# The first slot of a hybrid encoder kernel: x rows and constants asked for behind w_in, first products in one piece, tiles 2 and 3 normalised in step 0

## Chip, cores and metric

The kernel runs on all 8 cores of one Trainium2 chip, each core with one batch row of the prompt and four of the 32 sample sequences; no core talks to another. The metric is the device time in microseconds of the slowest core. All times of the trace are microseconds from the start of a core's span.

## The reference, cut to what matters

One encoder layer. What the change touches is the first projection: rows of x are normalised, multiplied with w_in, and split into queries, keys, values and pooling channels.

```python
h = rmsnorm(x, g_mix_pre)
z = h @ w_in                     # (tokens, 1280): q 512 | k 128 | v 128 | u 512
a = sink_attention(q, k, v, rel_bias, sinks)   # window of 3 chunks of 64
m = multiscale_pool(u)                         # windows 2, 4, 8, 16
x = x + rmsnorm(concat(a, m) @ w_out)
x = x + rmsnorm(swiglu(rmsnorm(x)))
x = x + sigmoid(x @ w_ple_gate) * (p @ w_ple)
```

A core computes this for 2048 prompt tokens and 64 sample tokens. Outputs also hold the last rows of k, v and u.

## The kernel before

Tokens are cut into 17 tiles: 16 of 128 prompt rows and one of 64 sample rows. Two tiles make a slot, whose transposed normalised rows are in `hT[slot % 2]`. The first stage walks the slots in steps (`STEPS`, four to a slot): step n scores attention chunk n, and spread over it are the products of the next slot (`proj`), the pooling and the output projection of earlier slots. After it six groups of tiles go through the feed-forward layers and the last gate. Each engine has its own instruction list in program order, written out by hand in the functions `tensor` (PE), `scalar` (ACT), `vector` (DVE), `gpsimd` (POOL) and `sync` (SP), and they meet in semaphores. An engine does its list strictly in order, so an instruction that waits holds back all behind it on that engine.

The start, before step 0, is what the change touches:

- **Loads.** `w_in` is loaded by four transfers on POOL's queue into `wA`, slab kp holding the rows of two contraction blocks (semaphores `ld_wA[0]` to `ld_wA[3]`). SP asks for x rows of tiles 0 to 3 (`xn_load`, tiles `xe`), waits for the last slab, and asks for tiles 4 to 6 and some constants. ACT asks for small constants, among them the permutation `j2`, writes the small bias table `rsb` to a scratch in memory, waits until it is written, and reads it back spread out as `Hk` and `Hks`. POOL asks for the cached keys `ckb` behind its first four reciprocal roots.
- **Normalising a tile.** ACT squares and sums the rows (`row_squares`), POOL makes the reciprocal root (`rstd`, two small instructions), DVE scales the rows into `hb` (`first_rows`), PE transposes (`norm_transposes`), and DVE multiplies by the gain into `hT` (`norm_cols`). All waits between these are semaphores.
- **Slot 0.** `first_slot(kp)` adds slab kp's part to all products of slot 0, in five banks of keys, queries and u and one of v, so that PE can start when the first slab is there. After the last slab the banks are read: keys and queries by ACT (`qk_copy`), u by DVE (`u_copy`), v by ACT.
- **Bias.** Two matmuls of `j2` with `Hk` turn the bias table into score layout in banks 0 and 1, DVE copies them to `bias`, and two small memsets follow (`d_zero`), for which `scores(0)` waits; `scores(0)` writes the same two banks.
- **Banks.** Products that are read once take the next of a ring of banks (`ring`), and `P.take` waits until the bank's last reader is done.

## Time and profile before

| | us |
|---|---|
| median of 3 runs | 806.57 |
| lowest and highest | 806.07 and 807.82 |
| the profiled execution's own time | 807.5 |
| its span on the slowest core (core 3) | 805.7 |
| spans of the eight cores | 799.3 to 805.7 |

The profile is one execution; its spans are the time between a core's first and last instruction. Each engine has a row of busy time, PEclk is the clock granted to TensorE as a share of full speed (1.0 is 2.4 GHz, 0.5 is 1.2 GHz), and DMA shares are of the core's 16 DMA engines. Rows of a timeline give start, duration, engine, line, operation, the tiles written and read, a count, and in brackets the idle time before it and what ended it. PE's rows often overlap by a tenth or two, since matmuls are pipelined. PE counts an f32 matmul as two passes, so L786 stands with x4 for two instructions.

### The profile page before, as it was taken

Reading aid. Unit: us, or ns where it says so; the run is one execution under the profiler, and the core shown is the slowest. Engines: PE = TensorE matmul, PEld = TensorE weight load, DVE = VectorE, ACT = ScalarE, POOL = GpSimd, SP = SyncE. Lnnn points to the kernel's source line nnn. Section 1 sums busy time; section 2 is a strip of 40 time slices with the busy share of each in tenths; the row PEclk is TensorE's granted clock in tenths of the full one; section 3 lists DMA queues with packets and bytes.
Section 4 is the critical chain, followed back from the end, with each engine's and each line's share of the span. In section 5 each row is a group of like instructions: output and inputs, shape, how many; then the busy total and the mean of one; then the engine's idle time right before and its main releaser. Section 6 shows DMA issues by size and latency. Waiting matters only on the chain.

```text
span 805.7 us, 12961 instructions; the slowest of 8 cores (799.3 to 805.7 us)
## 1 busy us (share of the span) xinstructions
PE 770.8 (96%) x5020; PEld 463.1 (57%) x5020; DVE 341.6 (42%) x751; ACT 288.1 (36%) x736; POOL 211.5 (26%) x280
## 2 busy tenths in 40 slices
PE   4779999999899999999999999999999999999997
PEld 3657677666455554555545555455554776566543
DVE  3473887687655431523224223332323243332125
ACT  2275787778442131323212222122321332222132
POOL 2274676566731023200320003200030211100010
PEclk9888999999999999999999999999999999999999
DMA  9985629418699898923440223202240144221001
GB/s 194 208 140 128 145 61 219 134 54 160 133 207 195 179 181 168 185 38 98 122 98 16 72 72 97 78 17 72 73 111 11 43 118 124 29 64 49 1 2 65
DMA packets 68221, 83.86 MB, mean 104 GB/s; under 512 B 36344, under 2 KB 50042, under 8 KB 68161
## 3 DMA queue, kind: packets, MB, share of 16 engines
q0 software_dynamic: 21808, 32.02, 24.3%
q1 hardware_dynamic: 45729, 50.28, 21.7%
q10 hardware_dynamic: 624, 0.75, 0.4%
q8 instruction: 40, 0.66, 0.3%
q14 instruction: 20, 0.16, 0.1%
HBM read 83.34 MB, written 17.66 MB: 125 GB/s over the span
## 4 chain that ended last, share of the span: by engine, by line
PE 70%; DMA 2%; DVE 1%; ACT 1%; issue 0%; SPq 0%; ACTq 0%; DVEq 0%
PE PS L676 20%; PE PS L653 17%; PE PS L660 16%; PE PS L751 7%; PE PS L637 3%; PE PS L620 3%; PE PS L741 2%; DMA y_p<-xn 1%; DMA pT<-pbf 0%; DMA x2T<-x2b 0%; PE PS L725 0%; DVE PS L1372 0%; DVE xn L1376 0%; SPq L1711 0%; ACT sig_x L1055 0%
## 5 line engine op out<-in xcount | busy, mean ns | idle before, releaser
L653 PE MATMUL PS<-hT,wg 128*128 128x384 bf16 (+1 forms) x880 | 156.4, 321 | 0.0
L660 PE MATMUL PS<-hT,wu 128*128 128x384 bf16 (+1 forms) x880 | 156.3, 321 | 0.0
L1326 DVE TENSOR_TENSOR actT<-PS,sg 128x384 bf16<-128x384 f32 (+2 forms) x116 | 60.2, 519 | 151.3 <-PE PS L660 127.6
L653 PEld LDWEIGHTS PS<-hT,wg 128*128 128x128 bf16 x880 | 85.4, 98 | 53.6 <-issue 0.4
L660 PEld LDWEIGHTS PS<-hT,wu 128*128 128x128 bf16 x880 | 86.1, 98 | 52.2
L988 ACT ACTIVATE sg<-PS 128x384 f32<-128x384 f32 (+2 forms) x116 | 53.2, 458 | 148.3 <-PE PS L653 105.5
L1508 POOL TENSOR_SCALAR stats<-stats 128x1 f32<-128x1 f32 (+1 forms) x50 | 12.8, 256 | 248.3 <-ACT x2b L998 101.9
L1552 POOL TENSOR_TENSOR Pn<-Sb,stats 128x768 bf16<-128x768 f32 (+3 forms) x36 | 47.3, 1314 | 78.0 <-DVE stats L1284 68.6
L459 PE MATMUL PS<-hT,wA 128*128 128x256 bf16 (+1 forms) x504 | 66.7, 288 | 0.0
L676 PE MATMUL PS<-wd_b,actT 128*128 128x512 bf16 (+1 forms) x272 | 64.3, 379 | 0.0
L676 PE MATMUL PS<-wd_c,actT 128*128 128x512 bf16 (+1 forms) x272 | 63.4, 379 | 0.0
L966 ACT ACTIVATE Sb<-Sb,stats 128x193 f32<-128x193 f32 (+3 forms) x132 | 57.7, 444 | 14.6 <-DVE stats L1270 11.5
L1335 DVE SCALAR_TENSOR_TENSOR PS<-PS,stats,gb 128x1024 f32<-128x1024 f32 x16 | 20.7, 1291 | 89.3 <-POOL stats L1511 89.3
L751 PE MATMUL PS<-wpg,x2T 128*128 128x512 bf16 x256 | 57.9, 379 | 0.3 <-DMA x2T<-x2b 0.3
L1579 POOL DMA_DIRECT2D pbf<-p_p x16 | 9.0, 565 | 185.0 <-DMA pT<-pbf 185.0
L459 PEld LDWEIGHTS PS<-hT,wA 128*128 128x128 bf16 x504 | 50.8, 102 | 9.1 <-issue 0.2
L998 ACT ACTIVATE x2b<-PS 128x1024 bf16<-128x1024 f32 x14 | 14.3, 1024 | 99.7 <-PE PS L676 89.5
L676 PE MATMUL PS<-wd_a,actT 128*128 128x512 bf16 (+1 forms) x204 | 49.6, 379 | 0.0
L1372 DVE SCALAR_TENSOR_TENSOR PS<-sig_x,PS 128x1024 f32<-128x1024 f32 x14 | 17.2, 1229 | 68.1 <-ACT sig_x L1055 68.1
L676 PEld LDWEIGHTS PS<-wd_b,actT 128*128 128x128 bf16 (+1 forms) x272 | 26.8, 99 | 31.9
L676 PEld LDWEIGHTS PS<-wd_c,actT 128*128 128x128 bf16 (+1 forms) x272 | 26.8, 99 | 31.9
L751 PEld LDWEIGHTS PS<-wpg,x2T 128*128 128x128 bf16 x256 | 24.8, 98 | 31.0 <-DMA x2T<-x2b 1.5
(183 smaller groups left out, 1063.7 us busy)
## 6 DMA issues: line engine op xcount, KB each, us to landing
xn<-sc_x SPq DMA_DIRECT2D x13, 512.0 KB, 3.6
xn<-sc_x POOLq DMA_DIRECT2D x11, 512.0 KB, 4.6
y_p<-xn SPq DMA_DIRECT2D x11, 512.0 KB, 2.6
xe<-x_p SPq DMA_DIRECT2D x8, 512.0 KB, 6.0
xn<-x_p SPq DMA_DIRECT2D x8, 512.0 KB, 7.8
wg<-w_gate POOLq DMA_DIRECT2D x4, 1024.0 KB, 13.5
wu<-w_up POOLq DMA_DIRECT2D x4, 1024.0 KB, 19.4
sc_x<-xe SPq DMA_DIRECT2D x8, 512.0 KB, 5.8
```

The costliest lines, as they stand in the source:

```text
L459: m = pe.matmul(PF[bank][:, j * n:(j + 1) * n], wA[:, k, wc:wc + 128], hT[s % 2][:, k, 0:n], start=(k == 0), stop=(k == 7))
L620: m = pe.matmul(PF[bank][0:b_ - a, :], src[:, j % 4, a:b_], wo[:, j, hf * 512:(hf + 1) * 512], start=(j == 0), stop=(j == 7))
L637: m = pe.matmul(PF[bank][:, c0:c0 + 256], w[blk][:, k, cc:cc + 128], hT2[:, k, 0:256], start=(k == 0), stop=(k == 7))
L653: m = pe.matmul(PF[gbank][:, 0:n], wg[blk][:, k, cc:cc + 128], hT2[:, k, 0:n], start=(k == 0), stop=(k == 7))
L660: m = pe.matmul(PF[ubank][:, 0:n], wu[blk][:, k, cc:cc + 128], hT2[:, k, 0:n], start=(k == 0), stop=(k == 7))
L676: m = pe.matmul(PF[bank + hf][0:rows, :], actT[:, c, j * 128:j * 128 + rows], wd(c)[:, hf * 512:(hf + 1) * 512], start=(c == 0), stop=(c = ...
L751: m = pe.matmul(PF[4 + hf][0:rows, :], x2T[:, k, 0:rows], wpg[:, k, hf * 512:(hf + 1) * 512], start=(k == 0), stop=(k == 7))
L966: act.activation(out=Sb[a % 2][:, pi, 0:1 + nk], in_=Sb[a % 2][:, pi, 0:1 + nk], func=AF.Exp, bias=stats[:, c0 + pi:c0 + pi + 1], scale=1. ...
L988: act.activation(out=sg[:, 0:GN[g]], in_=PF[b][:, 0:GN[g]], func=AF.Silu).then_inc(a_sg, 1)
L1326: dve.tensor_tensor(out=actT[:, c, 0:n], in0=PF[P.bank(uk)][:, u0:u0 + n], in1=sg[:, 0:n], op=ALU.mult).then_inc(d_act, 1)
L1335: dve.scalar_tensor_tensor(out=pq[0:rows, :], in0=pq[0:rows, :], scalar=stats[0:rows, c + 4:c + 5], in1=gb[0:rows, :], op0=ALU.mult, op1=A ...
L1552: pool.tensor_tensor(out=Pn[a % 2][:, 0:np_, k0:k0 + nk], in0=Sb[a % 2][:, 0:np_, 1:1 + nk], in1=stats[:, c0 + 8:c0 + 8 + np_].unsqueeze(2 ...
```

## The change

SP waits for the third slab (`ld_wA[2]`) before it asks for x rows of tiles 2 and 3. The cached keys are asked for in step 1, ahead of `w_out`, instead of before step 0; `j2` is asked for behind `Hks`. On PE the four parts of `first_slot` stand in a row, the bias matmuls follow them, and the transposes of tiles 2 and 3 stand in step 0, in banks of the ring instead of banks 0 and 1; the ring gets two more entries for it. ACT copies keys and queries of slot 0 before it squares tiles 2 and 3. DVE scales tiles 0 and 1 ahead of their `norm_cols`, and treats tiles 2 and 3 within step 0, after `biased_max(0)`.

```diff
--- before.py
+++ after.py
@@ -344,7 +344,7 @@
 
     P = PsumCounts()
 
-    ring = itertools.chain((3, 4, 5, 6, 7) * 5, itertools.cycle((3, 4, 5)))
+    ring = itertools.chain((3, 4, 5, 6, 7) * 5, (3, 4), itertools.cycle((3, 4, 5)))
     rows_ring = itertools.cycle((6, 7))
 
     N_qk = numbered((s, oc, p) for s in range(8) for oc in ((4, 0, 1, 3) if s < 7 else (4, 0, 1, 2, 3)) for p in range(2 if s == 7 else 1))
@@ -773,18 +773,14 @@
             pe.wait_ge(ld_sink, 48)
             pe.matmul(PF[bank][:, 0:5], sel[0:10, :], snk[0:10, 0:5], start=True, stop=True).then_inc(full[bank], 1)
             take_first_slot()
-            first_slot(0)
-            first_slot(1)
-            norm_transposes("n1", 2, 0)
-            norm_transposes("n1", 3, 1)
-            first_slot(2)
+            for kp in range(4):
+                first_slot(kp)
             pe.wait_ge(ld_j2, 16); pe.wait_ge(ld_hk, 32)
             for pi in (0, 2):
                 bank = pi // 2
                 for s, v in P.take(("bias", pi), bank, (d_bias, pi // 2 + 1)):
                     pe.wait_ge(s, v)
                 pe.matmul(PF[bank][:, 0:384], j2[:, 0, :], Hk[:, pi:pi + 2, 0:192], start=True, stop=True).then_inc(full[bank], 1)
-            first_slot(3)
             for n in range(STEPS):
                 i, cc = n // 4, n % 4
                 if n < NITEM:
@@ -795,6 +791,8 @@
                         pe.wait_ge(sm, v)
                     pe.wait_ge(ld_hks, 16)
                     pe.matmul(PF[bank][:, 0:144], j2[:, 1, :], Hks[:], start=True, stop=True).then_inc(full[bank], 1)
+                    norm_transposes("n1", 2, next(ring))
+                    norm_transposes("n1", 3, next(ring))
                 if 0 <= n - LAG - 1 < NITEM:
                     p_times_v(n - LAG - 1)
                 if i < 7:
@@ -1062,7 +1060,6 @@
             act.dma_start(out=snk[0:2, 0:4], in_=sinks_t[:, :]).then_inc(ld_sink, 16)
             act.dma_start(out=snk[2:10, 4:5], in_=bass.AP(tensor=sinks.tensor, offset=0, ap=[[1, 8], [1, 1]])).then_inc(ld_sink, 16)
             act.dma_start(out=sel[0:10, :], in_=c_sel[:, :]).then_inc(ld_sink, 16)
-            act.dma_start(out=j2[:], in_=c_j2.rearrange("p (k q) -> p k q", k=2)).then_inc(ld_j2, 16)
             for t in range(2):
                 row_squares("n1", t)
             act.wait_ge(d_rsb, 1)
@@ -1072,10 +1069,11 @@
             for hh in range(2):
                 act.dma_start(out=Hk[hh * 64:(hh + 1) * 64, :, :].rearrange("q j t -> q (j t)")[:, 0:960], in_=bass.AP(tensor=rb_dram.tensor, offset=hh * 1024, ap=[[1, 64], [1, 960]])).then_inc(ld_hk, 16)
             act.dma_start(out=Hks[:], in_=bass.AP(tensor=rb_dram.tensor, offset=48, ap=[[256, 8], [1, 16], [1, 144]])).then_inc(ld_hks, 16)
+            act.dma_start(out=j2[:], in_=c_j2.rearrange("p (k q) -> p k q", k=2)).then_inc(ld_j2, 16)
+            for z in z_of(0, 4, 1, 3):
+                qk_copy(0, z)
             for t in range(2, 4):
                 row_squares("n1", t)
-            for z in z_of(0, 4, 1, 3):
-                qk_copy(0, z)
             for n in range(STEPS):
                 i, cc = n // 4, n % 4
                 if 0 <= n - LAG - 1 < NITEM:
@@ -1383,8 +1381,8 @@
             full_of(("gcol", 0))
             dve.tensor_copy(out=gcol[0][:], in_=PF[P.bank(("gcol", 0))][:, 0:8]).then_inc(d_gcol, 1)
             first_rows(0)
+            first_rows(1)
             norm_cols("n1", 0)
-            first_rows(1)
             norm_cols("n1", 1)
             full_of(("gcol", 2))
             dve.tensor_copy(out=gcol[2][:], in_=PF[P.bank(("gcol", 2))][:, 0:8]).then_inc(d_gcol, 1)
@@ -1393,10 +1391,6 @@
             dve.tensor_copy(out=bias_s[:, 0:1], in_=PF[P.bank(("sinks",))][:, 4:5]).then_inc(d_snk, 1)
             for z in (V, Pn[0], Pn[1]):
                 dve.memset(z[:], 0.0).then_inc(d_clear, 1)
-            for t in (2, 3):
-                first_rows(t)
-            for t in (2, 3):
-                norm_cols("n1", t)
             for pi in (0, 2):
                 full_of(("bias", pi))
                 dve.tensor_copy(out=bias[:, pi:pi + 2, 1:193], in_=PF[P.bank(("bias", pi))][:, 0:384].rearrange("p (a t) -> p a t", a=2)).then_inc(d_bias, 1)
@@ -1413,9 +1407,13 @@
                 if n == 28:
                     state_vk(1)
                 if n == 0:
+                    for t in (2, 3):
+                        first_rows(t)
                     dve.wait_ge(g_init, 1)
                     for z in z_of(0, 5, 7):
                         u_copy(0, z)
+                    for t in (2, 3):
+                        norm_cols("n1", t)
                 for c in GU_AT.get(n, ((), ()))[0]:
                     times_both(c)
                 if cc == 0 and n in TR1_AT:
@@ -1586,7 +1584,6 @@
             pool.wait_ge(g_half, 1)
             for t in range(4):
                 rstd("n1", t)
-            pool.dma_start(out=ckb[:], in_=ck.rearrange("b k c -> k b c")).then_inc(ld_ck, 16)
             for n in range(STEPS):
                 i, cc = n // 4, n % 4
                 if (cc == 1 and n > 1 or n == 3) and n in HB1_AT:
@@ -1600,6 +1597,7 @@
                 if n in HB2_AT:
                     rstd("n2", HB2_AT[n])
                 if n == 1:
+                    pool.dma_start(out=ckb[:], in_=ck.rearrange("b k c -> k b c")).then_inc(ld_ck, 16)
                     pool.dma_start(out=wo[:], in_=w_out.rearrange("(k p) c -> p k c", p=128)).then_inc(ld_wo, 16)
                 if n == 20:
                     pool.dma_start(out=Vsc[:], in_=cv.rearrange("b k c -> k b c")).then_inc(ld_vsc, 16)
@@ -1723,6 +1721,7 @@
             sp.dma_start(out=identf[:], in_=c_ident[:, :]).then_inc(ld_identf, 16)
             xn_load(1)
             sp.dma_start(out=invc[:], in_=c_invc[:, :]).then_inc(ld_invc, 16)
+            sp.wait_ge(ld_wA[2], 16)
             xn_load(2)
             xn_load(3)
             sp.wait_ge(ld_wA[3], 16)
```

PE, the start up to the first products of slot 1, as it stands before. hb_70 and hb_71 are the two row buffers, here with tiles 2 and 3; hT_77 is slot 0, hT_78 slot 1; L538 are scores.

```order
L481 MATMUL PS<-hT_77,wA 128x256 x18
L487 MATMUL PS<-wA,hT_77 128x128 x4
L444 MATMUL PS<-ident,hb_70 128x128 x8
L444 MATMUL PS<-ident,hb_71 128x128 x8
L481 MATMUL PS<-hT_77,wA 128x256 x18
L487 MATMUL PS<-wA,hT_77 128x128 x4
L786 MATMUL PS<-Hk,j_115 128x384 x2
L481 MATMUL PS<-hT_77,wA 128x256 x18
L487 MATMUL PS<-wA,hT_77 128x128 x4
L538 MATMUL PS<-kT,qT_85 128x64 x4
L797 MATMUL PS<-Hks,j_115 128x144
L538 MATMUL PS<-kT,qT_85 128x128 x4
```

The same place now, from the last slab's part on.

```order
L481 MATMUL PS<-hT_77,wA 128x256 x18
L487 MATMUL PS<-wA,hT_77 128x128 x4
L783 MATMUL PS<-Hk,j_115 128x384 x2
L538 MATMUL PS<-kT,qT_85 128x64 x4
L793 MATMUL PS<-Hks,j_115 128x144
L444 MATMUL PS<-ident,hb_70 128x128 x8
L444 MATMUL PS<-ident,hb_71 128x128 x8
L538 MATMUL PS<-kT,qT_85 128x128 x4
L459 MATMUL PS<-hT_78,wA 128x256 x32
```

The bias matmuls moved from before the last slab's part to behind it, and the transposes of tiles 2 and 3 from between slabs 1 and 2 to directly ahead of the scores of chunk 1 and the products of slot 1 (L459).

DVE, the same stretch before. xe_59 and xe_60 are the rows of tiles 2 and 3, L1186 is `norm_cols`, L1402 copies the bias, L1273 to L1278 are `biased_max(0)`, L1224 copies u.

```order
L1194 TENSOR_SCALAR hb_70<-xe_59,stats 128x1024
L1194 TENSOR_SCALAR hb_71<-xe_60,stats 128x1024
L1186 TENSOR_TENSOR hT_78<-PS,gcol_67 128x8x128 x2
L1402 COPY bias<-PS 128x2x192 x2
L1405 MEMSET PS 128x2 x2
L1273 COPY Sb_94<-bias 128x4
L1274 TENSOR_TENSOR Sb_94<-PS,bias 128x4x64
L1278 TENSOR_REDUCE stats<-Sb_94 128x4
L1224 COPY uT<-PS 128x2x256 x2
L1284 RECIPROCAL stats<-stats 128x4
```

And now:

```order
L1396 COPY bias<-PS 128x2x192 x2
L1399 MEMSET PS 128x2 x2
L1271 COPY Sb_94<-bias 128x4
L1272 TENSOR_TENSOR Sb_94<-PS,bias 128x4x64
L1276 TENSOR_REDUCE stats<-Sb_94 128x4
L1192 TENSOR_SCALAR hb_70<-xe_59,stats 128x1024
L1192 TENSOR_SCALAR hb_71<-xe_60,stats 128x1024
L1222 COPY uT<-PS 128x2x256 x2
L1184 TENSOR_TENSOR hT_78<-PS,gcol_67 128x8x128 x2
L1282 RECIPROCAL stats<-stats 128x4
```

Four instructions of tiles 2 and 3 moved from ahead of the bias copies to behind the first softmax maximum, the last two of them behind the copies of u.

## Rows read from the trace of the kernel before

**Rows 1.** The page: its first line.

```profile
span 805.7 us, 12961 instructions; the slowest of 8 cores (799.3 to 805.7 us)
```

**Rows 2.** Stretches of core 3: length, busy time of five engines, PEclk, DMA share, GB/s.

```profile
43.00:46.00 3.00, 0.50 (x11) 0.36 (x7) 1.70 (x10) 3.00 (x11) 2.89 (x3) 1.00 0.22 23
46.00:48.00 2.00, 2.00 (x20) 1.43 (x18) 1.63 (x3) 2.00 (x10) 1.84 (x3) 0.78 0.88 129
80.00:100.00 20.00, 19.77 (x184) 14.01 (x181) 16.46 (x48) 15.83 (x53) 12.96 (x15) 1.00 0.72 148
```

**Rows 3.** Timeline of PE, core 3, from the third slab's part to step 3.

```profile
27.57 4.02 PE L481 MATMUL PS<-hT,wA 128*128 128x256 bf16 x18 [3.02 <-DMA wA<-w_in]
...
33.98 2.13 PE L481 MATMUL PS<-hT,wA 128*128 128x256 bf16 x18
...
36.26 0.24 PE L538 MATMUL PS<-kT,qT 64*128 64x64 bf16 x4
...
37.49 3.67 PE L459 MATMUL PS<-hT,wA 128*128 128x256 bf16 x32
...
45.72 0.61 PE L444 MATMUL PS<-ident,hb 128*128 128x128 bf16 x8 [2.50 <-ACT hb L902]
46.26 0.34 PE L538 MATMUL PS<-kT,qT 64*128 64x192 bf16 x4
```

**Rows 4.** Timeline of PE, core 0, whose clock stayed up from slab 2 on.

```profile
26.82 2.14 PE L481 MATMUL PS<-hT,wA 128*128 128x256 bf16 x18 [0.56 <-DMA wA<-w_in]
...
29.02 1.51 PE L786 MATMUL PS<-Hk,j 128*128 128x384 f32 x4
31.76 2.14 PE L481 MATMUL PS<-hT,wA 128*128 128x256 bf16 x18 [1.23 <-DMA wA<-w_in]
...
34.05 0.24 PE L538 MATMUL PS<-kT,qT 64*128 64x64 bf16 x4
...
44.05 0.34 PE L538 MATMUL PS<-kT,qT 64*128 64x192 bf16 x4
```

**Rows 5.** Spans of the cores: core 0.

```profile
core 0: 803.8 us, clock 0.991
```

**Rows 6.** DMA queues of core 3, 10 to 16 us: packets, MB, share of 16 engines.

```profile
q0 software_dynamic: 222, 0.53, 55.7%
q1 hardware_dynamic: 224, 0.80, 42.3%
```

**Rows 7.** Timeline of DVE, core 3: tiles 2 and 3, the bias, step 0.

```profile
23.11 0.75 DVE L1194 TENSOR_SCALAR hb<-xe,stats 128x1024 bf16<-128x1024 f32 x1 [0.75 <-POOL stats L1511]
23.78 2.35 DVE L1186 TENSOR_TENSOR hT<-PS,gcol 128x1024 bf16<-128x1024 bf16 x2
...
34.18 0.56 DVE L1402 COPY bias<-PS 128x384 f32<-128x384 f32 x1 [0.18 <-PE PS L786]
34.81 0.07 DVE L1405 MEMSET PS<- 128x2 f32 x2
...
37.61 1.28 DVE L1224 COPY uT<-PS 128x512 f32<-128x512 f32 x2
...
39.29 1.69 DVE L1273 COPY Sb<-bias 128x4 f32<-128x4 f32 x1
```

**Rows 8.** Timeline of ACT, core 3: squares of tile 3, last query copy, step 1's copies and rows.

```profile
20.52 1.04 ACT L893 ACTIVATE hb<-xe 128x1024 bf16<-128x1024 f32 x1
...
35.63 0.41 ACT L929 ACTIVATE qT<-PS 128x256 bf16<-128x256 f32 x1
...
42.41 0.40 ACT L966 ACTIVATE Sb<-Sb,stats 128x129 f32<-128x129 f32 x1 [1.34 <-DVE stats L1278]
...
44.45 1.13 ACT L902 ACTIVATE hb<-xe,stats 128x1024 bf16<-128x1024 f32 x1
```

**Rows 9.** Timeline of POOL, core 3: the cached keys' request, and step 0's window sum.

```profile
23.04 1.15 POOL L1589 DMA_DIRECT2D ckb<-ck  x1
...
38.98 1.98 POOL L1539 TENSOR_TENSOR winA<-uT 128x1080 f32<-128x1080 f32 x1 [14.80 <-DVE uT L1224]
```

## The prediction

> **What bounds the kernel now.** I read the page's first line, then stretches of the slowest core, then PE's timeline of the start, and then what ended PE's waits there. From about 80 us on PE is busy 19.8 of every 20 us [rows 2], so whatever the start loses or gains is carried to the end: the time is when PE gets into the dense part, plus a rest that this change does not touch. The reader is to find three marks in PE's timeline. E is the start of the scores of chunk 0, right behind the last products of slot 0: 36.26 on core 3, 34.05 on core 0 [rows 3, 4]. P is the start of slot 1's products, 37.49 on core 3. S is the start of the scores of chunk 3: 46.26 and 44.05. S minus E is 10.0 us on both cores, though their clocks differ before E: between the two marks a chain of softmax and copies sets the pace, and PE itself waits, 2.50 us just ahead of S for ACT's rows of tile 4 [rows 3]. The rest from S to the end of the span is 805.7 - 46.26 = 759.4 us on core 3 and 803.8 - 44.05 = 759.75 on core 0 [rows 1, 3, 4, 5]. So two questions decide: how much earlier E comes, and how much longer E to S gets.
>
> **Earlier arrival of the slabs.** PE waits for slabs 2 and 3: slab 2 on core 3 ends a 3.02 us wait at 27.57, slab 3 on core 0 ends one of 1.23 us at 31.76; on core 3 slab 3 lies ready, because PE is late [rows 3, 4]. Between 10 and 16 us SP's queue (q1), which then carries tiles 2 and 3 of x, takes 42.3% of the DMA engines and moves 0.80 MB, so 1 MB of x costs 1.05/0.80 x 0.423 x 6 = 3.3 us of all engines [rows 6]. These rows go behind slab 2. `j2` still lies in ACT's queue ahead of the end of slab 3, and the cached keys were behind the slabs on POOL's own queue: both are worth nothing here. That puts slab 2 at 27.57 - 3.3 = 24.3 and slab 3 at 31.76 - 3.3 = 28.5.
>
> Do the two tiles now meet slab 3? In the same stretch q0 and q1 moved 222 and 224 packets, turn by turn [rows 6]. They are asked for at 24.3 at the earliest, and slab 2's semaphore comes after its last packets have moved, so most of slab 3 has passed by the time they start; slabs 2 and 3 landed 31.76 - 26.82 = 4.9 us apart on core 0 [rows 4]. The delay lies between 0 and 3.3 us; I take 0, since the queue behind slab 2 is full of slab 3 from the moment slab 2's packets end. The Trainium skill (DMA: Bandwidth & Descriptors, section Queues, rings and completion order) says that each DMA engine serves the queues that have work in turn, a packet from each. By this rule, the trace agrees (222 to 224), two tiles that start with all of slab 3 still to come would hold it back by their whole price and nothing would be won at slab 3; the second rival prices that.
>
> PE then does slab 2's part from 24.3, in 2.3 us at full clock (2.14 and the v part) or about 4.3 at half (4.02 on core 3) [rows 3, 4], so to 26.6 or 28.6, and slab 3's part from 28.5 in 2.3 (31.76 to 34.05). That gives 30.8. PE has waited before both parts, and a wait like it cost core 3 1.9 us in slab 2's part (4.02 against 2.13) [rows 3]; I add 0.5 for a part of that, which gives **E = 31.3**, bounds 30.2 (both tiles and half of the rest gone, full clock) and 33. So core 3 gains 5.0 us here, but core 0 only 2.75, as its PE never ran late.
>
> **What moves behind E.** This is where the change pays. Before, P came 1.2 us after E, since tiles 2 and 3 were normalised while PE waited for slab 2, and the bias was made before slab 3's part, inside a wait on core 0. Now this follows E in DVE's and PE's lists, one after the other:
> - the bias matmuls 1.5 at full clock, 29.02 with 1.51 [rows 4]; they filled a wait, now they are in the open;
> - the second copy of the bias and the two memsets, 34.18 to 34.88, 0.7; the first copy lies beside the second matmul [rows 7];
> - scores and `biased_max(0)`, from 36.26 to the copies of u at 37.61, 1.35 [rows 3, 7];
> - two scalings of rows, 0.67 to 0.75 each, 1.4; two copies of u, 1.28; two `norm_cols`, 2.35 [rows 7];
> - four handovers between engines, 0.1 each, by the gap of 0.18 before the bias copy [rows 7], 0.4.
>
> The sum is 1.5 + 0.7 + 1.35 + 1.4 + 1.28 + 2.35 + 0.4 = 9.0, so P = 31.3 + 9.0 = 40.3 in place of 37.49. Beside this lie the squares of tiles 2 and 3: ACT is free at E - 0.2 (35.63 + 0.41 against 36.26), needs 2.2 for both, and POOL's roots stand ready by E + 3, before DVE comes to them at E + 4 [rows 3, 8]. The x rows, asked for at 24.3, need 3.3 and stand by 31, as ACT begins; were they 2 us later they would still be hidden nearly whole. The two transposes (0.6 each [rows 3]) lie beside the copies of u.
>
> The idle engine is a cost too. In 43 to 46 us PE was busy 0.50 of 3.00 us, and after that the granted clock fell: 0.78 in 46 to 48 us, so to the 1.2 GHz level within it [rows 2]. Between E + 1.5 and P PE now has under 3 us of small work in 7.5 us. So I expect P's first products at 1.2 GHz: the first bank pair (half of 3.67 [rows 3], 1.85) at half clock would take 1.7 to 1.9 more; the clock may rise within it, so I take 1.3, bounds 0 and 1.9.
>
> From P to S: 1.85 + 1.3, a handover 0.1, two copies of keys and queries by ACT 0.6 (each like the 0.41 of row 35.63, overlapped [rows 8]); then the exponentials of chunk 1 and what follows up to S as before, 42.41 to 46.26, 3.85 [rows 3, 8]. Before, the exponentials waited for DVE; now ACT's own copies, which stand ahead of them, are last. **S = 40.3 + 1.95 + 1.3 + 0.6 + 3.85 = 48.0**, so S - E becomes 16.7 in place of 10.0.
>
> **What costs nothing.** DVE's maximum of chunk 1 was held up, its 4-column copy took 1.69 and ended as POOL's window sum did (38.98 + 1.98) [rows 7, 9]; now the sum is over first and that hold-up goes, but the chain has moved to PE and ACT and gains nothing. The Trainium skill (SBUF — State Buffer, section SBUF: two separate sides) has an exclusive lock on the port pair that both engines share; the trace agrees, 1.69 for four columns. The request of the cached keys puts 1.15 us on POOL in step 1 [rows 9], ahead of `w_out` and of three window sums; their readers on DVE stand behind S. It is bounded by 0 and 1.15, and I take 0, as POOL has the exponentials to wait for there. DVE's new order of tiles 0 and 1 saves a microsecond before slab 0, which the wait for the slabs takes back. The two more ring entries move banks, not readers: 0 to 0.2.
>
> **The sum.** Core 3: 48.0 + 759.4 = 807.4. Core 0: 48.0 + 759.75 = 807.75, which is now the slowest. Against 805.7 that is +2.05. The profiled execution took 807.5 with a span of 805.7, so 809.6 would stand for it; it lay 0.9 above the median, so for the median 806.57 + 2.05 = **808.6 us**. The lesson of the sum is that the slowest core hides its own delay: with slabs 3.3 us earlier core 3 makes good its slow clock, and the cores without one have only the added 6.7.
>
> **Rivals.**
> 1. The cover holds better: E at 30.2 and the clock stays up at P. For it speaks that products in one piece leave fewer short waits before E; against it the 7.5 us of little work before P, longer than the stretch after which the clock fell at 46 us [rows 2]. It takes 1.1 + 1.3 off: 806.2.
> 2. The x rows meet slab 3 in the queues. For it the even turn taking, 222 to 224; against it the order of requests. If slab 3 is held back by more than 2 us, E is 33.8 and the time 808.6 + 2.5 = 811.1.
> 3. Faster than before: one episode of half clock goes. Rival 1 holds, and a part of a step's products that the clock slowed in the dense stretch runs at full clock, as the waits of core 3 before S no longer cool PE. An episode costs 1.9 us over 18 products (4.02 against 2.13 [rows 3]), so 1.7 over 16: 806.2 - 1.7 = 804.5. It decides from where S is at most 45 on the slowest core. Against it: PE idles more, not less.
> 4. The change does not bind, because the softmax chain and not P sets S: then E to S grows only by the bias, 2.3, and S = 43.6, which would give about 803.4. Against it: ACT's copies of slot 1's keys stand ahead of the exponentials of chunk 1 in its list, and cannot be done before P + 1.95.
>
> **How the numbers follow.** The forecast has 0.50, with an own range of 807.4 to 810.2; rival 1 has 0.22, rival 2 0.14, rival 3 0.09, rival 4 0.05. The range should leave out no more than 2 in 10: 805.6 leaves out rivals 3 and 4, 811.3 takes in rival 2. A difference of under 0.2%, 1.6 us, can't be told from none. Over 808.2 lie three quarters of the forecast (0.37) and rival 2, 0.51; under 804.95 lie rivals 3 and 4, 0.14; within lie rival 1 and the rest of the forecast, 0.35.
>
> **What would show it.** Slab 3's part starts at about 28.5 on PE with little or no wait behind slab 2's part; E at 31 to 32 on all cores, and the cores' spans closer together than 799.3 to 805.7; a wait of about 3 us of PE for DVE's `norm_cols` before P at 40; PEclk 0.5 around P; S at 48; copies by ACT and not DVE's maximum before the exponentials of chunk 1. Wrong if E is above 33 (rival 2), if P's products take 3.7 us as before (rival 1), or if S - E stays near 10 to 13 (rival 4).

## The result and the profile after

| | before | after |
|---|---|---|
| median | 807.82 (9 runs) | 811.56 (9 runs) |
| ratio after to before, 95% interval | | 1.0048, 1.0032 to 1.0064 |
| own time of the profiled execution | 807.5 | 811.82 |
| span of the slowest core | 805.7 (core 3) | 810.0 (core 6) |
| spans of the cores | 799.3 to 805.7 | 802.4 to 810.0 |

The change makes the kernel slower, by 3.9 us at the ratio of 1.0048. The forecast was 808.6, and its direction holds; the size is nearly double what was forecast (2.05 us), and the median of 811.56 lies just above the range, which ended at 811.3. That last step is a matter of the scale: the runs of before beside which it was measured have a median of 807.82, not the 806.57 that the forecast started from, and 1.0048 times 806.57 is 810.4, inside the range. What has to be explained is the difference, 3.9 us in place of 2.05. Some executions of any of these kernels show a lower clock on the cores of one die and take several per cent longer; all medians and ratios here are without them.

PE's timeline of the changed kernel, its slowest core, answers to [rows 3]. L481 is `first_slot`, L783 the bias matmuls, L538 scores, L444 transposes, L459 products of slot 1.

```profile
22.55 2.13 PE L481 MATMUL PS<-hT,wA 128*128 128x256 bf16 x18
24.52 0.39 PE L487 MATMUL PS<-wA,hT 128*128 128x128 bf16 x4
28.07 4.02 PE L481 MATMUL PS<-hT,wA 128*128 128x256 bf16 x18 [3.16 <-DMA wA<-w_in]
31.89 0.63 PE L487 MATMUL PS<-wA,hT 128*128 128x128 bf16 x4
32.31 2.23 PE L783 MATMUL PS<-Hk,j 128*128 128x384 f32 x4
35.55 0.24 PE L538 MATMUL PS<-kT,qT 64*128 64x64 bf16 x4 [1.01 <-DVE PS L1399]
35.72 0.51 PE L793 MATMUL PS<-Hks,j 128*128 128x144 f32 x2
37.77 1.86 PE L444 MATMUL PS<-ident,hb 128*128 128x128 bf16 x16 [1.54 <-DVE hb L1192]
39.57 0.40 PE L538 MATMUL PS<-kT,qT 64*128 64x128 bf16 x4
41.89 6.33 PE L459 MATMUL PS<-hT,wA 128*128 128x256 bf16 x32 [1.92 <-DVE hT L1184]
...
50.58 0.34 PE L538 MATMUL PS<-kT,qT 64*128 64x192 bf16 x4
```

Slab 3's part starts at 28.07 behind a wait of 3.16 us, then takes 4.02; PE waits three more times, for the bias (L1399), for the scaled rows (L1192) and for `norm_cols` (L1184), and the 32 products that took 3.67 us before take 6.33. The chunk 3 scores start at 50.58, and the rest is 810.0 - 50.58 = 759.4, the same as on core 3 before. On the mean of the eight cores the rest is 757.4, where it was 757.8. So the whole difference is made before 51 us.

The stretches of the same core, columns as in [rows 2], show the clock:

```profile
36.00:38.00 2.00, 0.46 (x5) 0.27 (x5) 1.90 (x5) 1.00 (x6) 0.00 (x0) 0.79 1.05 258
38.00:40.00 2.00, 1.97 (x20) 1.50 (x17) 2.00 (x4) 1.88 (x8) 0.44 (x1) 0.50 0.34 88
40.00:42.00 2.00, 0.11 (x1) 0.14 (x2) 2.00 (x5) 0.03 (x1) 1.64 (x2) 0.50 0.03 4
42.00:46.00 4.00, 4.00 (x20) 2.75 (x19) 1.39 (x3) 0.50 (x2) 3.83 (x6) 0.50 0.24 22
46.00:48.00 2.00, 2.00 (x14) 1.48 (x13) 0.18 (x1) 1.69 (x9) 1.82 (x3) 0.65 0.79 80
```

PE is busy 0.46 us of 36 to 38 and 0.11 of 40 to 42, and from 38 to 46 us and beyond it has 1.2 GHz: the products of 42 to 46 run on it throughout. DVE is busy 1.90 to 2.00 of each 2 us from 36 to 42; it is the engine that PE waits for.

DVE's timeline there, against [rows 7], shows the row of work that stands behind the bias:

```profile
33.93 1.20 DVE L1396 COPY bias<-PS 128x384 f32<-128x384 f32 x2 [16.02 <-PE PS L783]
35.21 0.07 DVE L1399 MEMSET PS<- 128x2 f32 x2
35.94 0.17 DVE L1271 COPY Sb<-bias 128x4 f32<-128x4 f32 x1 [0.67 <-PE PS L538]
...
36.88 1.41 DVE L1192 TENSOR_SCALAR hb<-xe,stats 128x1024 bf16<-128x1024 f32 x2
38.20 1.28 DVE L1222 COPY uT<-PS 128x512 f32<-128x512 f32 x2
39.40 2.34 DVE L1184 TENSOR_TENSOR hT<-PS,gcol 128x1024 bf16<-128x1024 bf16 x2
41.66 0.17 DVE L1282 RECIPROCAL stats<-stats 128x4 f32<-128x4 f32 x1
41.75 0.14 DVE L1271 COPY Sb<-bias 128x4 f32<-128x4 f32 x1
```

The two scalings (1.41), the two copies of u (1.28) and the two `norm_cols` (2.34) take what the prediction summed for them. The last row is the 4-column copy that took 1.69 before and takes 0.14 now that POOL's window sum is over.

### The profile page after: what moved, and what is told of

Read it like the earlier page. It is cut to its first block, busy times and chain, and to the rows that moved or that the text cites. A ratio compares the mean times of both kernels' runs of the same rounds, so it can differ in the third digit from the quotient of the medians.

```text
span 810.0 us, 12915 instructions; the slowest of 8 cores (802.4 to 810.0 us)
## 1 busy us (share of the span) xinstructions
PE 767.2 (95%) x4972; PEld 462.3 (57%) x5020; DVE 339.6 (42%) x751; ACT 288.3 (36%) x736; POOL 212.6 (26%) x280
## 4 chain that ended last, share of the span: by engine, by line
PE 65%; DMA 5%; DVE 2%; POOL 1%; issue 1%; ACT 1%; SPq 0%; POOLq 0%; ACTq 0%; DVEq 0%
PE PS L676 16%; PE PS L653 16%; PE PS L660 16%; PE PS L751 7%; PE PS L637 3%; PE PS L620 3%; DMA xn<-sc_x 2%; PE PS L741 2%; DMA pT<-pbf 1%; DMA hT<-hb 1%; POOL hb L1562 1%; DMA y_p<-xn 1%; ACT hb L891 0%; PE PS L725 0%; DVE PS L1370 0%
## 5 line engine op out<-in xcount | busy, mean ns | idle before, releaser
L459 PE MATMUL PS<-hT,wA 128*128 128x256 bf16 (+1 forms) x504 | 68.3, 292 | 1.9 <-DVE hT L1184 1.9
L459 PEld LDWEIGHTS PS<-hT,wA 128*128 128x128 bf16 x504 | 51.3, 103 | 12.6 <-issue 2.3
L676 PE MATMUL PS<-wd_a,actT 128*128 128x512 bf16 (+1 forms) x198 | 48.3, 379 | 0.3
L751 PEld LDWEIGHTS PS<-wpg,x2T 128*128 128x128 bf16 x256 | 24.9, 98 | 30.6 <-DMA x2T<-x2b 1.0
```

The costliest lines, as they stand in the source:

```text
L459: m = pe.matmul(PF[bank][:, j * n:(j + 1) * n], wA[:, k, wc:wc + 128], hT[s % 2][:, k, 0:n], start=(k == 0), stop=(k == 7))
L676: m = pe.matmul(PF[bank + hf][0:rows, :], actT[:, c, j * 128:j * 128 + rows], wd(c)[:, hf * 512:(hf + 1) * 512], start=(c == 0), stop=(c = ...
L751: m = pe.matmul(PF[4 + hf][0:rows, :], x2T[:, k, 0:rows], wpg[:, k, hf * 512:(hf + 1) * 512], start=(k == 0), stop=(k == 7))
```

## The experiments

Theory 1: two things make the loss, the work that the new order puts behind slab 3, and half clock that PE's waits bring with them. The rivals: it is the rows of tiles 2 and 3 that come too late; or the earlier slabs are a gain that something else hides.

Every run is read by the same marks. "Part 3" is the start of slab 3's part on PE, E0 the start of the scores of chunk 0, P that of slot 1's first products, S that of the scores of chunk 3, each the mean over the eight cores of one profiled execution, worked out from PE's timelines. The changed kernel, warm, warm3 and warmp differ in nothing ahead of that but spare matmuls in PE's wait for slab 3, and have part 3 between 27.6 and 28.4; so a single mark is good to about 0.8 us, and stretches between two marks repeat better. Ratios are to the kernel before on the same chip, and the medians come from several chips and are not to be set against each other. "Interval" is the 95% interval of the ratio. The code below is cut: `...` and lines in brackets stand for what is left out.

| run | part 3 | E0 | P | S | median | ratio, interval |
|---|---|---|---|---|---|---|
| before | 32.2 | 34.5 | 35.7 | 44.6 | | 1 |
| after | 28.4 | 34.5 | 40.8 | 49.2 | 811.56 | 1.0048, 1.0032 to 1.0064 |
| warm | 28.2 | 33.5 | 39.8 | 46.2 | 807.29 | 1.0021, 1.0010 to 1.0032 |
| warm3 | 28.2 | 33.3 | 39.6 | 47.7 | 808.53 | 1.0028, 1.0016 to 1.0040 |
| warmp | 27.6 | 33.7 | 40.0 | 46.3 | 807.52 | 1.0019, 1.0006 to 1.0031 |
| oldreq | 30.9 | 35.9 | 42.3 | 50.3 | 811.35 | 1.0070, 1.0054 to 1.0086 |
| wait1 | 30.0 | 36.3 | 42.7 | 50.9 | 813.00 | 1.0081, 1.0068 to 1.0094 |
| reqonly | 40.1 | 42.4 | 43.6 | 52.5 | 814.90 | 1.0104, 1.0088 to 1.0120 |
| bias3 | 28.8 | 31.1 | 38.8 | 47.1 | 808.62 | 1.0037, 1.0024 to 1.0050 |
| early | 28.5 | 33.5 | 38.2 | 46.5 | 807.72 | 1.0021, 1.0012 to 1.0030 |
| early_warm | 28.5 | 34.2 | 38.9 | 47.2 | 808.63 | 1.0031, 1.0020 to 1.0043 |
| early_warmp | 28.6 | 33.6 | 41.2 | 48.3 | 809.57 | 1.0037, 1.0025 to 1.0049 |
| bias3_warm | 29.3 | 31.7 | 39.2 | 45.6 | 806.60 | 1.0000, 0.9989 to 1.0011 |
| minor | 31.8 | 34.1 | 35.3 | 44.2 | 805.90 | 0.9996, 0.9986 to 1.0006 |
| before_warm | 32.3 | 34.6 | 35.9 | 44.6 | 806.82 | 1.0021, 1.0010 to 1.0032 |

In the main the ratio follows S: the span less S is 756.6 to 757.9 on the mean in all of these rows but before_warm. On single cores it varies more, 755.3 to 759.8 in the kernel before, and no run here tells why. Two rows stand off: before_warm has the S of before and 1.0021, bias3_warm has an S 1.0 later than before and 1.0000. With these limits S is the mark that decides, as the prediction took it.

### Spare matmuls: what the clock costs

```diff
+def fill(bank, k):
+    for _ in range(k):
+        pe.matmul(PF[bank][:, 0:512], wA[:, 0, 0:128], wA[:, 0, 0:512], start=True, stop=True)
 for kp in range(4):
+    if kp == 3: fill(0, 12)           # warm, warm3
     first_slot(kp)
...
+fill(warm_bank, 6)                    # warm, warmp: ahead of the transposes of tiles 2, 3
...
+    fill(bank, 8)                     # warm, warmp: in proj, ahead of the wait for hT of slot 1
     pe.wait_ge(d_hT["n1"], ...)
```

**warm.** 

> The changed kernel with spare matmuls on PE where it waits: 12 of 512 columns ahead of slab 3's part, 6 ahead of the transposes of tiles 2 and 3, 8 ahead of slot 1's first products; nobody reads what they write, and all outputs are as before. Theory 1, the half clock around these waits is the part of the loss that the prediction sized too small: slab 3's part takes 2.1 us on all cores in place of up to 4.0, slot 1's first products 3.7 in place of 5.2 to 6.5, the scores of chunk 3 start at 46 to 47.5 in place of 46.6 to 51.6, and the time falls by 2.5 to 3.5 us to about 808.5. Rival, the loss is all waiting for the rows of tiles 2 and 3 and the softmax, which the clock does not touch: the products get faster but the scores of chunk 3 and the time stay within 0.8 us of the changed kernel, 811.5.

Measured: 1.0021 in place of 1.0048, 2.2 us, a little under the 2.5 to 3.5 expected. PE's timeline of core 7, its slowest:

```profile
27.08 3.19 PE L473 MATMUL PS<-wA 128*128 128x512 bf16 x12
30.10 2.13 PE L494 MATMUL PS<-hT,wA 128*128 128x256 bf16 x18
...
32.29 1.51 PE L798 MATMUL PS<-Hk,j 128*128 128x384 f32 x4
34.81 0.24 PE L551 MATMUL PS<-kT,qT 64*128 64x64 bf16 x4 [1.01 <-DVE PS L1418]
...
41.06 3.67 PE L467 MATMUL PS<-hT,wA 128*128 128x256 bf16 x32 [0.71 <-DVE hT L1203]
```

Slab 3's part takes 2.13, the bias 1.51 and the 32 products 3.67, on this core and, within 0.05, on every other, where the changed kernel had up to 4.02, 2.23 and 6.47. Part 3 to S falls from 20.8 to 18.0 us. The rival, that the clock does not reach S, falls: the clock is 2.8 us of the way to S. The waits for DVE stay: E0 to P is 6.3 in both.

**warm3.** 

> The changed kernel with the 12 spare matmuls ahead of slab 3's part alone. Theory 1, two separate spells of half clock: this one removes the first (slab 3's part 2.1 us on all cores, the bias matmuls 1.5) and leaves the second (slot 1's first products 5.2 to 6.5 us). The scores of chunk 3 come 0.8 to 1.3 us earlier on the mean than the changed kernel's 49.2, the slowest core more, and the time is 1.5 to 2.5 us over the run with all spare matmuls. Rival, one spell: if the clock is up at slab 3 it stays up until slot 1's products, and the time is that of the run with all of them.

**warmp.** 

> The changed kernel with the 6 and 8 spare matmuls behind the scores of chunk 0 alone, none ahead of slab 3's part. Theory 1: slab 3's part still takes 3 to 4 us on about half of the cores, slot 1's first products 3.7 on nearly all; the scores of chunk 3 at about 47 on the mean, and the time 1 us over the run with all spare matmuls. Rival as in the run before: where slab 3's part is at half clock, the products are too.

Measured: 1.0028 and 1.0019. With the first spell mended alone, the products still take 4.98 to 6.17 us; with the second mended alone, slab 3's part still takes 2.9 to 4.0 on five cores and the products 3.67 on all. So there are two spells, each brought on by the wait ahead of it, and the rival of one spell falls. From part 3 to S the first is worth 1.3 us (20.8 to 19.5) and the second 2.1 (20.8 to 18.7); both together are 2.8. Some 0.3 of what is missing from the sum is another wait: in warm PE waits for `j2` ahead of the bias on four cores, 0.5 us on the mean of eight, in the changed kernel on one core, 0.2 on the mean. The times miss what was expected of them: warm3 lies 0.6 us over warm by the ratios, not 1.5 to 2.5, and warmp 0.2 under it, not 1 over. The intervals of all three lap over each other; only the marks part them.

### The requests

**oldreq**: the order of the changed kernel, the requests of the one before.

```diff
-sp.wait_ge(ld_wA[2], 16)              # ahead of xn_load(2), xn_load(3)
 # ckb asked for ahead of step 0, j2 ahead of the bias table, as before
```

> The changed kernel's order on all engines with the requests of the kernel before: x rows of tiles 2 and 3 with the first requests, the cached keys ahead of step 0, j2 ahead of the bias table. Theory 1, the later requests are a gain and the new order is the loss: slab 3 lands at 31 to 32 again, the end of its part moves 3 us later than in the changed kernel, P - E0 (scores of chunk 0 to slot 1's products) stays 6.35, and the time rises by 2 to 3 us to 814. Rival, it is the late x rows that PE waits for behind slab 3: then with early rows P - E0 falls and the time comes to that of the kernel before, 808, or under it.

Measured: 1.0070. Part 3 comes 2.5 us later than in the changed kernel, E0 to P is again 6.3, S is 1.1 later, and the time is 0.22% or 1.8 us above the changed kernel's, with intervals that lap over. So the later requests are a gain at slab 3 (2.5 us), of which 1 to 2 us reach the time, and the order costs more than they give. The rival that PE waits for late rows of tiles 2 and 3 falls: early rows change nothing behind slab 3.

**wait1**: one number.

```diff
-sp.wait_ge(ld_wA[2], 16)
+sp.wait_ge(ld_wA[1], 16)
```

> The changed kernel with one number changed: SP waits for slab 1 and not slab 2 before it asks for the x rows of tiles 2 and 3. Theory 1, requests that overlap a slab cost it their price: the rows share turns with slab 2 and then slab 3, both land 2 to 3 us later than in the changed kernel (slab 3 at 30.5 to 31.5), nothing behind slab 3 gets shorter, as the rows were not what it waited for, and the time rises by 1.5 to 2.5 us to about 810 to 812 on this scale. Rival, the rows are what slot 1 waits for: then P comes earlier and the time falls by 1 us or more.

Measured: 1.0081, 2.7 us over the changed kernel, where 1.5 to 2.5 were expected. Part 3 is 1.6 us later (2 to 3 expected), and PE waits 3.7 to 5.5 us for slab 3 on seven of eight cores, and on those seven its part takes 3.31 to 4.02; on the last, behind a wait of 1.73, it takes 2.14. Core 1, the slowest:

```profile
24.20 0.39 PE L487 MATMUL PS<-wA,hT 128*128 128x128 bf16 x4
30.11 4.02 PE L481 MATMUL PS<-hT,wA 128*128 128x256 bf16 x18 [5.53 <-DMA wA<-w_in]
33.93 0.63 PE L487 MATMUL PS<-wA,hT 128*128 128x128 bf16 x4
34.35 2.24 PE L783 MATMUL PS<-Hk,j 128*128 128x384 f32 x4
```

Two tiles of x that are asked for one slab sooner hold back the slab by half their 3.3 us, and the longer wait costs clock on top. This is the second rival of the prediction, brought about in another kernel; in the changed kernel itself it did not happen, as part 3 was at 28.4 on the mean.

**reqonly**: the requests of the changed kernel in the kernel before.

```diff
 xn_load(1)
 sp.dma_start(out=invc[:], ...)
+sp.wait_ge(ld_wA[2], 16)
 xn_load(2)
 xn_load(3)
 # and ckb in step 1, j2 behind Hks
```

> The kernel before with the changed kernel's requests alone: x rows of tiles 2 and 3 behind slab 2, cached keys in step 1, j2 behind the bias table; every engine's order stays that of before. Theory 1, the slabs come 3 us earlier but PE stands at the transposes of tiles 2 and 3, which now wait for rows asked for at 23: they come at about 31 to 32, then slabs 2 and 3 follow in one go, the scores of chunk 0 start near 38.5 to 39.5, slot 1's products 1.2 us later at full clock, the scores of chunk 3 near 48.5 to 49.5, and the time is 4 to 5 us over the kernel before, 810. Rival, the requests alone are the gain that the new order spoils: 803 to 804.

Measured: 1.0104 or 8.4 us, where 4 to 5 us were expected. PE, core 5:

```profile
21.80 0.39 PE L487 MATMUL PS<-wA,hT 128*128 128x128 bf16 x4
33.99 1.03 PE L444 MATMUL PS<-ident,hb 128*128 128x128 bf16 x8 [11.81 <-DVE hb L1194]
35.60 1.03 PE L444 MATMUL PS<-ident,hb 128*128 128x128 bf16 x8 [0.57 <-DVE hb L1194]
36.43 4.05 PE L481 MATMUL PS<-hT,wA 128*128 128x256 bf16 x18
...
42.07 2.13 PE L481 MATMUL PS<-hT,wA 128*128 128x256 bf16 x18
```

PE stands 11.81 us at the transposes of tiles 2 and 3, which wait for rows that were asked for behind slab 2, then runs slab 2's part at half clock. The requests could not move without the order. E0 to S stays 10.1, as in the kernel before (10.2).

### The order behind slab 3

**bias3**: the bias matmuls back ahead of slab 3's part, `j2` asked for early.

```diff
-for kp in range(4):
+for kp in range(3):
     first_slot(kp)
 (the two bias matmuls)
+first_slot(3)
```

> The changed kernel with the two bias matmuls ahead of slab 3's part, as they stood before, and j2 asked for early as before; x rows of tiles 2 and 3 and the cached keys stay late. Theory 1, the bias costs 2.9 us behind slab 3 and hides in the wait ahead of it: the scores of chunk 0 start with the end of slab 3's part, P and the scores of chunk 3 come 2 to 3 us earlier, the time falls to about 808.5 to 809.5. Rival, the bias table itself comes late (its read back is in the same full queues): PE waits for it ahead of slab 3's part, that part is late by as much, and the gain is under 1 us.

Measured: 1.0037. E0 comes 3.4 us earlier, at the end of slab 3's part as expected, but P only 2.0: E0 to P grows to 7.7. DVE's timeline of core 1 shows what is late next:

```profile
33.82 0.42 DVE L1277 TENSOR_REDUCE stats<-Sb 128x4 f32<-128x260 f32 x1
34.61 0.75 DVE L1193 TENSOR_SCALAR hb<-xe,stats 128x1024 bf16<-128x1024 f32 x1 [0.37 <-POOL stats L1510]
36.12 0.75 DVE L1193 TENSOR_SCALAR hb<-xe,stats 128x1024 bf16<-128x1024 f32 x1 [0.76 <-POOL stats L1510]
```

DVE now waits for POOL's roots and so for ACT's squares, which stand behind the copies of slot 0; in the changed kernel the bias had covered them. By the ratios the time fell by less than half of what S did (1.0048 to 1.0037, 0.9 us, with intervals that lap over), S by 2.1 us. Two things were mended at once here, the place of the bias and the late `j2`.

**early**: bias3, and tiles 2 and 3 squared ahead of slot 0's copies, scaled ahead of `biased_max(0)`, `norm_cols` ahead of the copies of u.

```diff
+for t in range(2, 4): row_squares("n1", t)      # ACT
 for z in z_of(0, 4, 1, 3): qk_copy(0, z)
-for t in range(2, 4): row_squares("n1", t)
...
+for t in (2, 3): first_rows(t)                   # DVE, ahead of step 0
 (step 0) biased_max(0)
-for t in (2, 3): first_rows(t)
+for t in (2, 3): norm_cols("n1", t)
 u_copy ...
-for t in (2, 3): norm_cols("n1", t)
```

> The changed kernel with the bias ahead of slab 3's part (j2 early), and with tiles 2 and 3 taken as soon as their rows are there: ACT squares them ahead of slot 0's copies, DVE scales them ahead of the softmax maximum of chunk 0 and multiplies by the gain ahead of the copies of u. Theory 1, all of the loss is what stands in a row behind slab 3: the scores of chunk 0 start near 31, slot 1's products at 35 to 36.5 as in the kernel before, the scores of chunk 3 near 44.5 to 46, and the time is 805 to 807, within 0.2% of the kernel before. Rival, the late x rows are the bound: rows that land at 29 and 31 put the squares at 29 to 32, the products at 38, as in the run with the bias ahead of slab 3, 808.5.

Measured: 1.0021 to bias3's 1.0037 (the intervals lap over), and P at 38.2, not at 35 to 36.5. ACT's timeline of core 5, its slowest:

```profile
30.22 1.06 ACT L892 ACTIVATE hb<-xe 128x1024 bf16<-128x1024 f32 x1 [18.45 <-DMA xe<-x_p]
...
31.53 1.06 ACT L892 ACTIVATE hb<-xe 128x1024 bf16<-128x1024 f32 x1 [0.16 <-DMA xe<-x_p]
...
32.59 0.36 ACT L934 ACTIVATE kT<-PS 128x256 bf16<-128x256 f32 x1
```

The rows are there at 30.2 and 31.5 (the first at 28.7 to 30.6 over the cores), and here they are the bound, as the rival had it: taken at once, they hold back slot 0's copies behind them on ACT and so E0 (33.5 against 31.1). This order brings slot 1 no sooner than 38.2 with rows that are asked for behind slab 2; whether another could, no run shows.

**early_warm.** 

> The run before with 8 spare matmuls of 512 columns ahead of slab 2's part, which nobody reads. Theory 1: slab 2's part takes 2.1 us on all cores in place of up to 3.8, the slowest core comes 1 to 1.5 us earlier, the median 804.5 to 806. Rival, the wait for slab 3 covers it: no difference to the run before beyond 0.5 us.

Measured: 1.0031 to early's 1.0021, no gain; the intervals lap over. Slab 2's part was at full clock on six of eight cores of early anyway, so there was little to mend; the half clock of early stands at slot 1's products (5.24 to 6.55).

**early_warmp.** 

> The run that takes tiles 2 and 3 as soon as their rows land, with spare matmuls in both waits behind slab 3: 22 of 126 columns ahead of the scores of chunk 0, 8 of 512 ahead of slot 1's products. Theory 1: the products take 3.7 us in place of 5.2 to 6.6, the scores of chunk 3 start near 44.5 to 45 in place of 46.5, level with the kernel before (44.6), and the time is within 0.1% of the kernel before: all of the loss is then given back by order and clock, and none of the 3.6 us of earlier slabs is left as a gain, as the rows of tiles 2 and 3 set the pace. Rival: the earlier slabs show as a gain once the rest is taken away, 1 to 3 us under the kernel before.

Measured: 1.0037, worse than early, and the run does not answer its question. Its spare matmuls ahead of P take a bank whose reader is a copy of u:

```profile
38.47 3.59 PE L462 MATMUL PS<-wA 128*128 128x512 bf16 x8 [1.86 <-DVE uT L1233]
41.86 4.63 PE L467 MATMUL PS<-hT,wA 128*128 128x256 bf16 x32
```

They wait until 38.47, run at half clock for 3.59 us and push P behind them. Spare work that itself waits behind a reader cost time here.

**bias3_warm**: bias3 with 8 and 8 spare matmuls in the two waits before P.

> The changed kernel with both remedies that worked alone: the bias ahead of slab 3's part with j2 early, and spare matmuls, 8 of 512 columns ahead of the transposes of tiles 2 and 3 and 8 ahead of slot 1's first products. Theory 1: the two losses, work in the open behind slab 3 and half clock at slot 1's products, add up: P stays near 38.5 as with the bias alone, the products take 3.7 us, the scores of chunk 3 start at 44.5 to 45 on the mean, the same as in the kernel before (44.6), and the time is within 0.15% of the kernel before, 806 to 807. Rival: the earlier slabs are a gain that order and clock hid, and with both mended the kernel is 1.5 us or more under the kernel before.

Measured: 1.0000, 0.9989 to 1.0011. The products take 3.67 on all cores, S is at 45.6, 3.6 us before the changed kernel's. So with the place of the bias and the clock mended the loss is gone, and there is no gain: the rival falls at the size it was given (1.5 us or more). The order is mended only in part, though: E0 to P is still 7.6 us where the kernel before has 1.2, and part 3 to S 16.2 in place of 12.4. Part 3 is 2.8 us earlier than before, and the tiles that are still normalised in the open take this back; a kernel that covered them too was not tried. P was 39.2 and not 38.5, since part 3 came 0.5 us later here than in bias3.

### Small parts, and the kernel before with spare matmuls

**minor.** The kernel before with `first_rows(1)` ahead of `norm_cols("n1", 0)` and the cached keys asked for in step 1. 

> The kernel before with the two small parts of the change alone: DVE scales tile 1 ahead of the gain of tile 0, and the cached keys are asked for in step 1. Theory 1: both lie beside waits for slabs and for the softmax; the time is that of the kernel before within 0.5 us. Rival: the request of 1.15 us on POOL in step 1 holds up the window sums and costs up to 1.15 us, or the earlier first part gains up to 1 us.

Measured: 0.9996, 0.9986 to 1.0006: no difference, as was expected. The request on POOL in step 1 costs nothing that can be told.

**before_warm.** 

> The kernel before with spare matmuls on PE: 10 of 512 columns ahead of slab 2's part and 10 ahead of the transposes of tile 4, all outputs as before. If the half clock of the start costs the kernel before too, then slab 2's part takes 2.1 us on all cores (it took 3.2 to 4.0 on four of the eight), the slowest core's scores of chunk 3 start near 44.3 in place of 46.3, and the median falls by 1 to 2 us, to about 806. If the clock there is covered by the wait for slab 3, the time stays within 0.5 us.

Measured: 1.0021, slower, where a gain or nothing was expected. Slab 2's part is at 2.13 on all cores, but on three of them slab 1's part was at half clock, the spare matmuls then ran at half clock too, and slab 2's part began at 29.3 to 29.6. S stays at 44.6 on the mean. Of the 1.7 us the profile shows 0.6 in the rest behind S (758.4 on the mean against 757.8, core 1, the slowest, at 761.3). The cause stays open.

## Why the prediction was right in direction and wrong in size

- **S decides, the rest is fixed.** Held: the rest is 759.4 us on the slowest core before and after, and 757.8 and 757.4 on the mean. It is not fixed core by core, 755.8 to 759.4 in the changed kernel.
- **Arrival of slab 3, 28.5 by 3.3 us of x rows taken away.** Held: 28.1 on core 6, a mean of 28.4. That the x rows don't meet slab 3 (0 of 0 to 3.3) held too; wait1 shows half the price once they do.
- **`j2`, worth nothing.** Nearly: asked for behind the bias table, it lands at 31.6 on core 1, and PE waits for it behind slab 3's part. The other seven cores of the changed kernel did not wait; four cores of warm did, 0.47 to 1.83 us.

```profile
31.62 1.56 PE L783 MATMUL PS<-Hk,j 128*128 128x384 f32 x4 [1.56 <-DMA j<-c_j]
```

- **The mark E.** The prediction sums E = 31.3 as the end of slab 3's part, and calls it the start of the scores of chunk 0. In the new order the bias stands between the two, so its own sum has these scores at 33.6. Its sign "wrong if E is above 33 (rival 2)" therefore points to the wrong rival: they started at 32.3 to 36.7, while slab 3 came on time.
- **The row of work behind E, 9.0 us.** Held: from the first bias matmul to P it took 8.86 to 8.91 on the five cores whose bias matmuls ran at full clock (1.51 to 1.56), and 9.3 to 9.6 on the other three (1.93 to 2.23). From the scores of chunk 0 to P it was 6.34 or 6.35 on all eight, and the working has 6.7 for it. The rival that the change does not bind falls: S less E0 is 14.2 to 15.2 on all cores, 10.0 to 10.4 before.
- **The clock, the step that failed.** The working added 0.5 us ahead of E and 1.3 at P. On core 6 slab 3's part took 1.9 more than at full clock (4.02 against 2.13), the bias 0.7 (2.23 against 1.51), and the 32 products 2.66 (6.33 against 3.67), of which the forecast counted the first 16 only. Its own sums: from part 3 to the scores of chunk 0 7.5 us in place of 5.1, from P to S 8.7 in place of 7.7, less 0.4 each for E0 to P and the earlier slab, makes 50.6 in place of 48.0. The first 16 products kept within the bound of 1.9: ACT's copy of their keys starts 3.61 behind P, 1.7 more than the 1.95 at full clock. What the forecast left out is that the second 16 run at half clock as well, and then ACT waits for them:

```profile
45.50 0.38 ACT L933 ACTIVATE kT<-PS 128x256 bf16<-128x256 f32 x1 [5.47 <-PE PS L459]
...
48.26 0.60 ACT L921 ACTIVATE qT<-PS 128x512 bf16<-128x512 f32 x1 [0.57 <-PE PS L459]
```

- **Why the first spell was sized too small.** The prediction looked for little or no wait ahead of slab 3's part. It had slab 2 at 24.3 and its part done at 26.6 or later; PE began that part at 23.3 on the mean, on two cores with no wait at all, so that slab 2 came earlier still. The wait ahead of slab 3's part was 3.16 to 4.10 us on four cores, and these four ran the part at 3.1 to 4.0; on the other four it was 0.15 to 2.19, and they took 2.14. warm takes both spells away and lands at an S of 46.2 on the mean.
- **The slowest core.** Failed as well: the cores were to come closer together, and "products in one piece" does not level them. The spread of S grew from 2.3 us (43.95 to 46.26) to 5.0 (46.57 to 51.62). On the mean of the cores S is 49.2, 1.2 over the forecast; the four latest, 49.96 to 51.62, are the four with both spells, and the forecast took a part of a spell for the slowest core. The latest S is not on the slowest core itself: core 4 has 51.62 and a rest of 757.4, core 6 has 50.58 and 759.4.
- **Nothing for keys, banks and DVE's order of tiles 0 and 1.** Held for the keys and DVE's order (minor). The two ring entries were not tried alone.
- **Rival 4's time.** The 803.4 is a span; on the medians' scale of the other rivals it is 804.2. Nothing hangs on it.
- **Queues in turn.** In wait1 the queues of POOL, SP and ACT moved nearly as many packets each between 24 and 26 us on core 1, and slab 3 came 1.6 us later on the mean, half of the 3.3 that the prediction had as the whole price. The Trainium skill (DMA: Bandwidth & Descriptors, section Queues, rings and completion order) states that an engine which has work from several queues takes a packet from each in turn, and the trace agrees, 71, 68 and 71.

## What to carry to other kernels

A transfer that is moved behind another takes its consumers with it: ask what covered the consumers' work before, and add up what of it now stands in a row behind the last arrival. Here 3.7 us of earlier weights bought 5 us of normalising and 3 us of bias in the open. Where PE is left with waits like these (1.5 to 4 us) ahead of a dense piece, price that piece at half clock on the slowest core, all of it and not its first bank, and take the worst core rather than the mean when the metric is the slowest of eight.

## What the runs showed of the hardware

- Spare matmuls in the waits held the clock: products of 32 matmuls took 3.67 us on all eight cores with them (warm, warmp, bias3_warm) and 5.18 to 6.47 without (after). The granted clock from 36 to 42 us was 1.00 on all eight cores of warm; on core 6 of the changed kernel it was 0.50 from 38 on. Eight such matmuls that waited behind a copy ran at half clock and took 3.59 us, and the 32 products behind them 4.63 (early_warmp, core 1).
- Slab 3's part took 2.14 us behind waits of 0.15 to 2.19 us and 3.08 to 4.02 behind waits of 3.16 to 4.10 (after), 2.14 behind 1.73 and 3.31 to 4.02 behind 3.69 to 5.53 (wait1).
- DVE's copy of four columns took 1.69 us beside POOL's window sum and 0.14 once the sum was over.
